# Naming the first quad's sixteen experts at once, not the best eight ahead

### Which function is being tuned?

```python
def block(xb):                                    # peer_ffn
    qry = (xb @ w_pq).reshape(t, PEER_HEADS, 2, PEER_HALF)
    sc = jnp.einsum('thpd,hpnd->thpn', qry, sub_keys)
    v1, i1 = lax.top_k(sc[:, :, 0], kk)           # kk = 16, of 128 keys
    v2, i2 = lax.top_k(sc[:, :, 1], kk)
    cand = (v1[..., :, None] + v2[..., None, :]).reshape(t, PEER_HEADS, kk * kk)
    cid = (i1[..., :, None] * PEER_NKEYS + i2[..., None, :]).reshape(t, PEER_HEADS, kk * kk)
    top_s, pos = lax.top_k(cand, kk)
    eid = jnp.take_along_axis(cid, pos, axis=-1)
    gate = jax.nn.softmax(top_s, axis=-1)
    act = jax.nn.gelu(jnp.einsum('thkd,td->thk', u_emb[eid], xb), approximate=False)
    return jnp.einsum('thk,thkd->td', gate * act, v_emb[eid])
```

### What was edited?

The first quad's sixteen experts are named by the same code as the second's. The pass over eight candidates by eight, its tile and its own naming are gone, and the first gather waits until all sixteen names are written.

```diff
-EIDS_AT = (0, PTOP // 2, PTOP)
...
-                if j in EIDS_AT:
-                    pool.wait_ge(eid_ready, EIDS_AT.index(j) + 1)
+                if j % PTOP == 0:
+                    pool.wait_ge(eid_ready, j // PTOP + 1)
...
             for q in range(QUADS):
                 e.wait_ge(score_copied, q + 1)
                 for w in range(2):
                     found = first8(val[:, 2 * q + w, :], idx[:, 2 * q + w, :], score[:, 2 * q + w, :])
-                named = 0
-                if q == 0:
-                    link(found)
-                    add_pairs(q, 8, cand[q][:, 0:64])
-                    link(first8(cval[:, q, :], cpos_8[:], cand[q][:, 0:64]))
-                    name_experts(q, 0, 8, cpos_8[:], 8).then_inc(eid_ready, 1)
-                    named = 8
                 for w in range(2):
                     found = next8(val[:, 2 * q + w, :], idx[:, 2 * q + w, :], score[:, 2 * q + w, :])
                 link(found)
                 add_pairs(q, PTOP, cand[q])
                 link(first8(cval[:, q, :], cpos[:, q, :], cand[q]))
                 link(next8(cval[:, q, :], cpos[:, q, :], cand[q]))
                 e.tensor_scalar(low[:, q:q + 1], cval[:, q, 0:1], -1.0, None, ALU.mult).then_inc(gate_low, 1)
-                last = name_experts(q, named, PTOP, cpos[:, q, :], PTOP)
-                last.then_inc(eid_ready, 1)
+                name_experts(q, cpos[:, q, :]).then_inc(eid_ready, 1)
```

More of the change, by code:

```diff
@@ L184, in build @@
         idx, idx_f = sb("idx", QUADS * 2, PTOP, dt=U32), sb("idx_f", QUADS * 2, PTOP)
-        cval, cpos, cpos_8 = sb("cval", QUADS, PTOP), sb("cpos", QUADS, PTOP, dt=U32), sb("cpos_8", 8, dt=U32)
+        cval, cpos = sb("cval", QUADS, PTOP), sb("cpos", QUADS, PTOP, dt=U32)
         rank, rank_f = sb("rank", QUADS * 2, PTOP, dt=U32), sb("rank_f", QUADS * 2, PTOP)
@@ L695, in add_pairs @@
                                      val[:, 2 * q + 1, None, 0:n].to_broadcast([P, n, n]), ALU.add))
[L697 to L713, removed]
@@ new lines, in name_experts @@
+            def name_experts(q, positions):
+                both = slice(2 * q, 2 * q + 2)
+                shape = [P, 2, PTOP, PTOP]
+                e.tensor_copy(idx_f[:, both], idx[:, both])
+                e.tensor_scalar(rank[:, 2 * q], positions, PTOP.bit_length() - 1, None, ALU.logical_shift_right)
+                link(e.tensor_scalar(rank[:, 2 * q + 1], positions, PTOP - 1, None, ALU.bitwise_and))
+                link(e.tensor_copy(rank_f[:, both], rank[:, both]))
+                hits = hit[q].rearrange("p (w k r) -> p w k r", w=2, r=PTOP)
+                link(e.tensor_tensor(hits, rank_f[:, both, :, None].to_broadcast(shape),
+                                     iota[:, None, None, :].to_broadcast(shape), ALU.is_equal))
+                link(e.tensor_tensor(hits, hits, idx_f[:, both, None, :].to_broadcast(shape), ALU.mult))
+                link(e.tensor_reduce(pick_key[:, both], hits, AX_X, ALU.add))
+                return e.scalar_tensor_tensor(out=eid[:, PTOP * q:PTOP * q + PTOP], in0=pick_key[:, 2 * q],
+                                              scalar=float(NKEYS), in1=pick_key[:, 2 * q + 1], op0=ALU.mult, op1=ALU.add)
```

### What does the profiler show before the change?

The page is one execution under the profiler, slowest core; times in us unless marked ns, Lnnn a source line. Parts: engine busy times, 40 slices in busy tenths (PEclk is TensorE's granted clock), DMA queues, the critical chain, the costliest instruction groups (busy, mean ns, idle before and its releaser), DMA issues.

```text
span 280.7 us, 3423 instructions; the slowest of 8 cores (277.5 to 280.7 us)
## 1 busy us (share of the span) xinstructions
PE 163.5 (58%) x1334; PEld 82.6 (29%) x1334; DVE 159.2 (57%) x400; ACT 37.6 (13%) x93; POOL 38.8 (14%) x44
## 2 busy tenths in 40 slices
PE   0680059986999999964494533427334333344954
PEld 0550026434443464452252102301000000002733
DVE  2679983099945986832303910999535444444524
ACT  2440020000104010231021002321000000000020
POOL 1000000000000000000000672208544230000210
PEclk9997559997999999999579555755555555555775
DMA  6999999999999999999999999999999999999970
GB/s 148 318 329 347 346 348 332 343 349 334 344 344 337 319 333 341 327 354 344 342 340 340 343 335 342 337 316 340 334 344 353 315 326 342 351 336 348 325 288 20
DMA packets 13072, 90.90 MB, mean 324 GB/s; under 512 B 1613, under 2 KB 1921, under 8 KB 2305
## 3 DMA queue, kind: packets, MB, share of 16 engines
q1 hardware_dynamic: 7632, 53.88, 56.4%
q0 software_dynamic: 5072, 35.65, 37.3%
q10 hardware_dynamic: 353, 1.17, 1.7%
HBM read 90.56 MB, written 0.13 MB: 323 GB/s over the span
## 4 chain that ended last, share of the span: by engine, by line
DMA 46%; PE 23%; DVE 17%; another core or an unknown queue 7%; issue 3%; ACT 2%; POOL 1%; DVEq 0%; POOLq 0%; SPq 0%; ACTq 0%
DMA ring<-experts,eid 23%; PE ps L862 13%; DMA h<-keys_in 10%; DVE ring L516 8%; DMA ring<-stream 8%; DMA ring<-gate_tail 4%; PE ps L905 2%; DMA own<-own_in 2%; PE ps L889 1%; PE ps L875 1%; PE ps L1098 1%; PE ps L852 1%; PE ps L797 1%; DVE shared L759 1%
## 5 line engine op out<-in xcount | busy, mean ns | idle before, releaser
L1098 PE MATMUL ps<-ring,lhs 128*32 128x256 f32 x256 | 33.3, 608 | 50.4 <-DVE lhs L750 48.9
L346 POOL DMA_INDIRECT ring<-experts,eid x32 | 35.0, 1093 | 195.5 <-DVE eid L711 154.0
L759 DVE CUSTOM_DVE_ANT_0 shared<-ring,shared 128x1024 f32<-128x1024 f32 x32 | 39.2, 1225 | 38.9 <-DMA ring<-experts,eid 38.7
L862 PE MATMUL ps<-ring,h 128*128 128x512 f32 x128 | 56.2, 595 | 0.0
L516 DVE CUSTOM_DVE_ANT_0 ring<-ring,c_row 128x1024 f32<-128x1024 f32 x40 | 46.6, 1221 | 5.5 <-DMA ring<-stream 3.2
L862 PEld LDWEIGHTS ps<-ring,h 128*128 128x128 f32 x128 | 23.9, 190 | 28.1 <-issue 28.1
L1098 PEld LDWEIGHTS ps<-ring,lhs 128*32 128x32 f32 x256 | 7.3, 138 | 73.5 <-issue 72.9
L367 ACT ACTIVATE shared<-ps 128x512 f32<-128x512 f32 (+2 forms) x17 | 8.2, 505 | 72.1 <-PE ps L870 24.9
L462 ACT ACTIVATE gelus<-dots 128x1 f32<-128x1 f32 x32 | 6.5, 203 | 80.2 <-DVE dots L759 77.9
L1060 PE MATMUL ps<-ring,hfT 128*32 128x256 f32 x128 | 10.8, 479 | 9.6 <-DMA ring<-stream 9.6
L905 PE MATMUL ps<-h,ring 128*64 128x256 f32 x16 | 5.2, 495 | 18.8 <-ACT h L394 18.8
(11 more groups left out here) (218 smaller groups left out, 171.2 us busy)
## 6 DMA issues: line engine op xcount, KB each, us to landing
ring<-stream SPq DMA_DIRECT2D x49, 1024.0 KB, 33.1
ring<-ridden SPq DMA_DIRECT2D x1, 1336.0 KB, 17.6
h<-xT ACTq DMA_DIRECT2D x1, 1024.0 KB, 8.5
h<-keys_in SPq DMA_DIRECT2D x1, 1024.0 KB, 27.0
ring<-gate_tail POOLq DMA_DIRECT2D x1, 768.0 KB, 11.7
ring<-gate_tail POOLq DMA_DIRECT2D x2, 384.0 KB, 8.8
ring<-experts,eid POOLq DMA_INDIRECT x32, 33.8
ring<-gate_tail POOLq DMA_DIRECT2D x2, 256.0 KB, 5.1
```

The lines of the kernel that those rows point to most:

```text
L346: pool.indirect_dma_start(out=unit(n), out_offset=None, in_=experts, in_offset=bass.IndirectOffsetOnAxis(ap=eid[:, j:j + 1], axis=0)).then ...
L759: e.tensor_tensor_reduce(u_prod, unit(n)[:, 0:D], h_spread, 1.0, 0.0, ALU.mult, ALU.add, dots[:, j:j + 1]).then_inc(dot_ready, 1)
L862: last = e.matmul(ps[:, banks[c], :], h[:, k, P * c:P * c + P], block_w, start=(k == 0), stop=(k == KC - 1))
L1098: last = e.matmul(ps[quarter(dq), EXPERTS, 0:DQ], lhs[j % LHS_RING][:], unit(n)[:, first:first + DQ], start=(j == 0), stop=(j == N_GATHERS ...
```

### How fast was the old version?

| | before |
|---|---|
| time, median of 3 runs | 282.49 us (282.17 to 282.58) |
| the profiled execution | 282.52 us |
| its span, slowest core | 280.7 us |
| spans of all cores | 277.5 to 280.7 us |
| PE, DVE, ACT, POOL busy | 58%, 57%, 13%, 14% |
| HBM read | 90.56 MB, 323 GB/s over the span |
| DMA queues, share of 16 engines | stream 56.4%, gathers and tail 37.3% |
| chain that ended last | DMA 46%, PE 23%, DVE 17% |

### Did it help?

The edit cost 0.97% of the run time.

The changed kernel is slower: 285.31 us (median; 283.12 to 285.62) against 282.33 us for the kernel before, ratio 1.0097, 95% interval 1.0071 to 1.0122. In a second measurement it took 284.41 us against 282.59 us, ratio 1.0049 (1.0023 to 1.0074). (The ratios, which are not the quotients of the medians beside them, leave out runs in which one die ran over 1% longer than the other at a lower clock: here one of before at 286.11 us, and in the experiments 285.46 and 285.18 us with four products and 287.74 us with two.)

What follows compares the result with a forecast made beforehand. The prediction took the DMA engines to bound the kernel; the 5.5 us later first gather would be covered by queued stream, and the head start and dropped pass were worth nothing, giving 282.5 us, range 281.6 to 283.5 us.

Steps and rivals of the forecast that it cites:

- The delay of the first gather: Naming all sixteen takes 9.25 us from the scores, so the first gather starts near 161.2 instead of 155.68 us.
- The 0.46 us added to the end of the naming: Time from the last naming step to the gather's row, added to names standing at 160.8 us.
- the DMA engines never run dry: During the 5.5 us delay they move queued stream instead of gathers; the same bytes end at the same time.
- The first quad's scores arrive at 151.51 us: Start of the first quad's naming, from which its names were put at 160.8 us.
- the stock of streamed weights: Stream queued from 155.68 us: about 4.4 units, 13.6 us of work at full rate, against a 5.5 us hole.
- The strongest way to a slower kernel: Some engines finish their stream early and idle; a quarter of 5.5 us lost gives 283.9 us; slower had chance 0.20.
- the second naming comes 1 to 3 us sooner: Stream's last units, second naming and first dot product come 1 to 3 us sooner, worth nothing at the end.

Runs made afterwards that it cites:

- four products: Kernel before, with four products of 1,024 elements on VectorE (5.0 us) ahead of the first quad's naming: 285.24 us against 281.66 us, ratio 1.0132.
- with two: Kernel before, with two products of 1,024 elements on VectorE (2.5 us) ahead of the first quad's naming: 282.29 us, ratio 1.0022.

### Why was the prediction wrong?

The change made the kernel slower, 285.31 us beside 282.33 us, where no difference was forecast. The main cause: on a core whose first scores come late, the DMA engines run out of streamed weights before the first gather's data flow, and the idle time is added to the span. In the profiled run of the changed kernel core 4 had its scores at 157.34 us, issued its first gather at 166.87 us, and lost 4.8 us of its DMA engines between 162 and 171 us; its span was 283.4 us, the others' 277.1 to 281.1 us. With only the first gather's wait moved to all sixteen names, in the kernel before, the time rose from 282.59 to 285.88 us. With the changed naming kept and the first eight gathers issued early, it was 281.69 us beside 281.66 us before. With 5.0 us of idle work put ahead of the old naming it rose from 281.66 to 285.24 us. So it is the time of the first gather that makes the loss, not how or how many experts are named.

Point by point:

- The delay of the first gather was forecast as 5.5 us, from 155.7 to 161.2 us. The mechanism and size held: scores to first gather took 9.53 us where it took 4.17 us before, and six of the eight cores issued at 159.7 to 162.0 us. (The 0.46 us added to the end of the naming run from the start of its last step, so they are 0.2 us too much.)
- The forecast was that the DMA engines never run dry, because the streamed weights still queued outlast the delay. On the late core they ran dry, and two steps behind the forecast failed. The first: "The first quad's scores arrive at 151.51 us". That was one core of one run, and the prediction let it stand for all cores and runs, while the metric is the slowest core. In the profiled run of the kernel before, scores arrived at 150.6 to 152.4 us on all eight cores, so the spread across cores gave no warning; but TensorE was busy for 29.4 to 30.0 us of the 30 us from 90 to 120 us on every core, at full clock, so there was next to no idle time to take up a lower one. In the changed kernel's run cores 4 and 5 were granted 0.81 of the clock, between the levels of 1.2 and 2.4 GHz (0.5 and 1.0), for 85 to 130 us, and had scores at 157.3 and 155.6 us. With the early gather such lateness was free: when 2.5 us of idle work were put ahead of the old naming, two cores at 0.81 had their scores at 155.7 and 155.9 us, issued their first gather at 162.3 and 162.6 us, and had spans of 279.4 and 278.6 us. The early naming was the slack that absorbed it. A lower clock did not make every core late, though: when the changed kernel was measured again, all eight cores stood at 0.85 to 0.87 over that stretch, with scores from 151.90 to 155.62 us.
- The second: the stock of streamed weights was mis-sized. It was put at 13.6 us of work from 155.7 us, which would last to 169.3 us; on core 4 the share begins to fall at 162 and is at 0.19 in 166 to 167 us. The estimate had counted only the first nine gathers, and called the rest of the traffic up to 176.9 us stream, but thirteen had been issued by then. The page of the kernel before gives a better count: the stream's queue and the small load queue moved 53.88 + 1.17 = 55.1 MB, and the first 22 slices of the profiled core, all before any gather, sum to 50.9 MB at 154.4 us. That leaves 4.2 MB, 12 us at 340 GB/s, and an end at 166.5 us, an estimate. By the stock of the prediction even core 4, with data about 2 us after an issue at 166.87 us, would have had next to no hole, so the loss needed both steps to fail. The Trainium skill (DMA: Bandwidth & Descriptors, SWDGE vs HWDGE vs iDMA) says that each engine takes turns between the queues of the two kinds of DMA; by that rule, and with packets of like size on both queues (53.88 MB in 7632 and 35.65 MB in 5072), the 2.8 MB of stream left at about 158.5 us, when the first gather's data may flow, are shared with as much of gathers and end 16 us later, near 175 us, an estimate. The trace of the kernel before agrees: TensorE waited for the last streamed unit until 176.88 us.
- The strongest way to a slower kernel that the prediction named was partly right: engines that end their stream share early and idle. It priced this at a quarter of the gap on any core, 283.9 us. The true form was nearly the whole gap on the late core (4.8 us), about 1 us on core 5, and little or none elsewhere.
- The start of a gather was left out. In the changed kernel made 6.3 us later still, one core had nothing else queued at its first gather: the first bytes came about 2 us after the issue began, and full rate about 4 us after. The hole therefore opens with a first gather near 164 us, though the stream lasts to 165 or 166 us: over all profiled runs the engines of cores with a first gather up to 164.00 us miss at most 0.4 us, those at 164.36 to 165.74 us 0.6 to 1.8 us, those from 166.87 us on 2.6 to 10.3 us.
- The forecast that the second naming comes 1 to 3 us sooner held in its direction (175.2 us on the profiled core before, 166.5 to 170.5 us on all cores after) and, as forecast, was worth nothing, since the dot products wait for gathers.

What stays open: why one run has cores at 0.81 and another has none. The kernel with the early gather met that clock too and hid it, so the loss of a measurement should depend on how often a run has a late core: 5 of 6 runs in the first measurement and 6 of 10 in the second had a span above 282.0 us, with ratios of 1.0097 and 1.0049. Open too is a part of the slow cores' time: in the profiled run of the second measurement the slowest core (span 282.9 us, first gather at 165.16 us) had only 0.6 us missing, and two cores without a hole reached 281.4 and 281.7 us.

### What carries over to other kernels?

Where DMA engines are busy throughout, ask when the queue would run dry if the next issue came later, and count it from the queue's total bytes less the sum of the slices, not from landings. Do it for the latest core that a run can have, at a lower TensorE clock, not for the one in the trace: an issue that seems early without need may be the slack that a late core lives on. Here a later first gather cost nothing until that stock was gone, and then about 1 us of idle DMA engines for each us: 2.6 us with a gather at 167.53 us, 10.3 us at 174.53 us.

### What did the runs show of the hardware?

In one run of one program, cores of one die differed in granted clock for a whole stage: 85 to 130 us at 0.81 on cores 4 and 5, and 0.96 and 0.98 on cores 6 and 7. In the profiled run of the second measurement all eight stood at 0.85 to 0.87 over the same stretch. The Trainium skill (TensorE: Matmul & The Clock Gate, Part 1: The HAM clock gate) tells of a peak-current limit that takes a whole die to 13/16 of the clock. The value agrees with the 0.81 measured on cores 4 and 5; the reach doesn't, as two of four cores had it, and here the measurement decides. Whether that limit is the cause was not tested.

The 16 DMA engines of a core don't run dry at once: on core 4 their share fell from 0.89 to 0.02 over 5 us. The Trainium skill (DMA: Bandwidth & Descriptors, Latency and other measured facts) puts the first byte of a GpSimd DMA at about 1 us; with nothing else queued, in the changed kernel made 6.3 us later still, the gather of 128 rows of 8 KB showed about 2 us from the start of its issue (174.53 us) to the first bytes (176.5 us), of which the issue itself took 1.14 us.
